# x in two blocks with x_quad and mask made on the chip, and the last two v tiles by columns

**Profile.** The page is one execution under the profiler, slowest core; times in us unless marked ns, Lnnn a source line. Parts: engine busy times, 40 slices in busy tenths (PEclk is TensorE's granted clock), DMA queues, the critical chain, the costliest instruction groups (busy, mean ns, idle before and its releaser), DMA issues. The chain is left out here.

```text
span 403.5 us, 4442 instructions; the slowest of 8 cores (398.0 to 403.5 us)
## 1 busy us (share of the span) xinstructions
PE 289.9 (72%) x1607; PEld 109.3 (27%) x1607; DVE 185.7 (46%) x518; ACT 72.0 (18%) x196; POOL 74.7 (19%) x93
## 2 busy tenths in 40 slices
PE   3879699999995565547572476788968748656665
PEld 1435464463331011213231322323312212211001
DVE  2271333510014002281879889999989744530001
ACT  1320223211021000002003242334124312210000
POOL 2000200000022000000141324233335642331000
PEclk9999799997999556665688555555589965555556
DMA  6999999999999999999999999999999999999992
GB/s 187 306 316 336 344 339 339 330 350 331 335 343 341 343 323 351 335 346 335 324 283 325 335 330 333 340 326 340 331 335 331 330 325 336 335 335 332 326 333 90
DMA packets 16750, 130.15 MB, mean 323 GB/s; under 512 B 2460, under 2 KB 3100, under 8 KB 5536
## 3 DMA queue, kind: packets, MB, share of 16 engines
q1 hardware_dynamic: 7352, 66.48, 49.2%
q0 software_dynamic: 9376, 63.38, 47.0%
HBM read 133.32 MB, written 0.26 MB: 331 GB/s over the span
## 5 line engine op out<-in xcount | busy, mean ns | idle before, releaser
L761 DVE CUSTOM_DVE_ANT_0 sq<-ring,psum 128x1024 f32<-128x1024 f32 x64 | 75.5, 1217 | 24.8 <-DMA ring<-in_peer_u,idx 22.6
L1096 PE MATMUL psum<-xt,ht 96*128 96x512 bf16 x128 | 57.4, 556 | 20.5 <-DVE dot L761 17.0
L1168 PE MATMUL psum<-ring,ht 128*32 128x512 f32 x248 | 52.0, 923 | 17.2 <-DMA ring<-in_peer_v,idx_v 16.9
L397 POOL DMA_INDIRECT ring<-in_peer_u,idx x32 | 30.3, 947 | 120.4 <-DVE idx L784 77.1
L394 POOL DMA_INDIRECT ring<-in_peer_v,idx_v x31 | 30.9, 998 | 54.6 <-DVE dot L761 24.4
L847 PE MATMUL psum<-ring,xt 128*32 128x256 f32 x256 | 25.5, 561 | 16.2 <-DMA ring<-in_w_pq 16.2
L988 PE MATMUL psum<-ring,ht 128*128 128x512 f32 x64 | 33.4, 646 | 0.0
L847 PE MATMUL psum<-ring,mixt 128*32 128x512 f32 x128 | 22.9, 859 | 12.9 <-DMA ring<-in_w_out 12.9
L1096 PEld LDWEIGHTS psum<-xt,ht 96*128 96x128 bf16 x128 | 9.3, 112 | 66.8 <-DVE dot L761 53.2
L873 PE MATMUL psum<-ring,ht 128*128 128x320 f32 x64 | 23.0, 484 | 0.0
L501 ACT ACTIVATE dot_act<-dot 128x1 f32<-128x1 f32 x32 | 9.4, 294 | 75.5 <-DVE dot L761 68.4
(11 more groups left out here) (234 smaller groups left out, 296.5 us busy)
## 6 DMA issues: line engine op xcount, KB each, us to landing
ring<-in_w_z SPq DMA_DIRECT2D x8, 2048.0 KB, 33.7
ring<-in_w_out SPq DMA_DIRECT2D x8, 2048.0 KB, 28.8
ring<-in_w_pq SPq DMA_DIRECT2D x7, 2048.0 KB, 43.6
ring<-in_w_lat SPq DMA_DIRECT2D x8, 832.0 KB, 20.6
ring<-in_w_uq SPq DMA_DIRECT2D x4, 768.0 KB, 26.7
xt<-in_xt SPq DMA_DIRECT2D x4, 512.0 KB, 13.0
ring<-in_w_ukv SPq DMA_DIRECT2D x2, 1024.0 KB, 26.3
ring<-in_w_pq SPq DMA_DIRECT2D x2, 1024.0 KB, 38.0
```

Of the source, the lines that this page charges most:

```text
L397: G.indirect_dma_start(ring[:, (G0 + g) % SLOTS, :], None, d["peer_u"], bass.IndirectOffsetOnAxis(idx[:, half, pair:pair + 1], 0)).then_in ...
L761: V.tensor_tensor_reduce(junk[:, cs], ring[:, use % SLOTS, cs], psum[:, 4 + 2 * a:6 + 2 * a, :].rearrange("p b n -> p (b n)"), 1.0, 0.0, A ...
L1096: ins = MM(bank[4 + j], pick_row[0:PARTS * T, n % PAIRS].rearrange("p a n -> p (a n)"), x_rows[0:PARTS * T, QC * j:QC * (j + 1)], start=Tr ...
L1168: ins = MM(psum[T * j:T * (j + 1), 2, :], coefs[:, n, :], w[:, :, j, :], start=n == 0, stop=n == TILES - 2)
```

**Timings so far.**

| what | us |
|---|---|
| median of 3 runs | 404.87 (404.59 to 405.49) |
| profiled execution, its own time | 405.34 |
| span of its slowest core (6) | 403.5 |
| spans of cores 0 to 3 | 401.6 to 402.4 |
| spans of cores 4, 5, 7 | 398.0 to 398.8 |
| TensorE busy | 289.9 (72% of the span) |
| DVE busy | 185.7 (46%) |
| DMA | 130.15 MB, mean 323 GB/s |

**Task.**

```python
h = rmsnorm(x, norm_mix_g)
z_a, c_q, c_kv, k_rope = jnp.split(h @ w_in, SPLIT_POINTS, axis=-1)
out_a = gmlp_mixer(z_a, ...)                       # gelu, rmsnorm, masked spatial matmul
out_b = mla_mixer(c_q, c_kv, k_rope, ...)          # allowed = key // 64 <= query // 64
x = x + jnp.concatenate([out_a, out_b], -1) @ w_out
xb = rmsnorm(x, norm_ffn_g)
u = u_tab[experts]; vv = v_tab[experts]            # rows of 2048 floats
a = gelu(einsum('thkd,td->thk', u, xb))
x = x + einsum('thk,thkd->td', g * a, vv)
```

**Change tried.** The first stage loads x in two blocks of 8 KB a partition and the latent blocks in pairs, with gains, quarter_rows and consts on ScalarE's queue. The mask is compared on the chip from a chunk row that the first matmuls spread; x by quarters is turned out of xt on TensorE, in place of a load. The last two v tiles come in five column pieces: both left halves, the right half of tile 30, two quarters of tile 31.

```diff
+HALF_PIECES = [(0, 2), (2, 2)]
+LAST_ORDER = [(TILES - 2, 0), (TILES - 1, 0), (TILES - 2, 1), (TILES - 1, 1), (TILES - 1, 2)]
-CONSTS, N_CONSTS = spans([("mask", SEQ), ("causal", T), ("rope_q", ROPE), ("rope_k", NB * ROPE)])
+CONSTS, N_CONSTS = spans([("causal", T), ("rope_q", ROPE), ("rope_k", NB * ROPE)])
@@ SyncE @@
-            for n in range(N_LAT):
+            for n in range(0, N_LAT, 2):
                 if n < 4:
-                    sp.dma_start(xt[:, 4 * n:4 * n + 4, :], d["xt"][:, 4 * n:4 * n + 4, :]).then_inc(xt_in[n], 16)
-                if n == 0:
-                    sp.dma_start(gains[:, :], d["gains"]).then_inc(S["gains_in"], 16)
-                    sp.dma_start(quarter_rows[0:QUADS, :], d["quarter_rows"]).then_inc(S["quarter_rows_in"], 16)
-                load(LAT0 + n, d["w_lat"][n], 2 * LAT)
-                if n == 4:
-                    sp.dma_start(consts[:, :], d["consts"]).then_inc(S["consts_in"], 16)
+                    at = n // 2
+                    sp.dma_start(xt[:, 8 * at:8 * at + 8, :], d["xt"][at]).then_inc(xt_in[at], 16)
+                at = LAT0 + n
+                sp.dma_start(ring[:, at:at + 2, :].rearrange("p s n -> p (s n)")[:, 0:4 * LAT], d["w_lat"][n // 2]).then_inc(slot_in[at], 16)
...
-            sp.dma_start(x_quad[:, :], d["x_quad"]).then_inc(S["x_quad_in"], 16)
@@ GpSimd, the gathers @@
-                if (what, tile) == ("v", TILES - 1):
-                    for i, (a, n) in enumerate(PIECES):
+                if (what, tile) == ("v", TILES - 2):
+                    continue
+                elif (what, tile) == ("v", TILES - 1):
+                    pool.wait_ge(*freed(G0 + g - 1 - SLOTS))
+                    for k, (m, i) in enumerate(LAST_ORDER):
+                        a, n = (HALF_PIECES if m == TILES - 2 else PIECES)[i]
@@ ScalarE @@
+            act.dma_start(gains[:, :], d["gains"]).then_inc(S["gains_in"], 16)
+            act.dma_start(quarter_rows[0:QUADS, :], d["quarter_rows"]).then_inc(S["quarter_rows_in"], 16)
+            act.dma_start(consts[:, :], d["consts"]).then_inc(S["consts_in"], 16)
...
             for c in range(4):
-                act.wait_ge(xt_in[c], 16)
+                act.wait_ge(xt_in[c // 2], 16)
+                if c == 0:
+                    act.wait_ge(S["mask_set"], 1)
                 A(sq[:, 4 * c:4 * c + 4, :], xt[:, 4 * c:4 * c + 4, :], ACT.Square).then_inc(S["sq_done"], 1)
+            act.wait_ge(S["x_quad_mm"], 1)
+            A(x_quad[:, :], bank[6], ACT.Copy).then_inc(S["x_quad_out"], 1)
             root(S_X, "x_mean", "x_root")
@@ DVE @@
             dve.wait_ge(S["gains_in"], 16)
+            dve.wait_ge(S["rows_spread"], 1)
+            V.tensor_scalar(mask[:, :], bank[6][:, 0:SEQ], gain("chunk"), NEG, ALU.is_gt, ALU.mult).then_inc(S["mask_set"], 1)
...
-            dve.wait_ge(S["v_used"], TILES - 1)
+            dve.wait_ge(S["v_used"], TILES - 2)
             step(V.tensor_tensor(x2[:, :], bank[2], x2[:, :], ALU.add))
             for i, (a, n) in enumerate(PIECES):
-                dve.wait_ge(S["v_used"], TILES + i)
+                dve.wait_ge(S["piece_used"], LAST_ORDER.index((TILES - 1, i)) + 1)
@@ TensorE @@
-            for m in range(2):
-                ins = MM(bank[4 + m], quarter_rows[0:QUADS, 0:P], quarter_rows[0:QUADS, P + m * QC:P + (m + 1) * QC], start=True, stop=True)
+            for m in range(3):
+                n = min(QC, N_ROWS - P - m * QC)
+                ins = MM(bank[4 + m][:, 0:n], quarter_rows[0:QUADS, 0:P], quarter_rows[0:QUADS, P + m * QC:P + m * QC + n], start=True, stop=True)
...
+            pe.wait_ge(S["mask_set"], 1)
             pe.wait_ge(S["patterns_set"], 1)
+            for k in range(KD):
+                j, m = divmod(k, 4)
+                ins = MM(psum[T * j:T * (j + 1), 6, m * P:(m + 1) * P], xt[:, k, 0:T], ident, start=True, stop=True)
+            ins.then_inc(S["x_quad_mm"], 1)
...
+            def add_last_pieces():
+                pe.wait_ge(S["coef_ready"], TILES)
+                for k, (m, i) in enumerate(LAST_ORDER):
+                    pe.wait_ge(*piece_in[k])
...
+                        for j in range(QUADS):
+                            ins = MM(psum[T * j:T * (j + 1), b, 0:n * FOURTH], coefs[:, m, :], w[:, a:a + n, j, :], start=not late, stop=late)
+                    ins.then_inc(S["piece_used"], 1)
```

More of the change, by code:

```diff
@@ L102 @@
 GAINS, N_GAINS = spans([
-    ("mix", KD), ("ffn", KD), ("qn", Q_RANK // P), ("kvn", KV_RANK // P), ("k", 1), ("bs", 2)])
+    ("mix", KD), ("ffn", KD), ("qn", Q_RANK // P), ("kvn", KV_RANK // P), ("k", 1), ("bs", 2), ("chunk", 1)])
 GAIN_ROWS, N_GAIN_ROWS = spans([("ffn", QC), ("v", GW // QUADS), ("q", QK), ("kr", ROPE)])
+N_ROWS = P + N_GAIN_ROWS + SEQ
 S_X, S_XQ, S_CQ, S_CKV, S_Q, S_V, S_X2 = slice(0, 2), slice(2, 3), slice(3, 4), slice(4, 6), slice(6, 8), slice(8, 9), slice(9, 10)
@@ L125, in build @@
         consts = sb("consts", [P, N_CONSTS])
+        mask = sb("mask", [P, SEQ])
         patterns = sb("patterns", [P, N_PATTERNS])
@@ L156, in build @@
         idx = sb("idx", [P, HALVES, PAIRS], U32)
-        idx_last = sb("idx_last", [P, len(PIECES)], U32)
+        idx_last = sb("idx_last", [P, 2, len(PIECES)], U32)
         gates = sb("gates", [P, HALVES, PAIRS])
@@ L200, in build @@
         x_rest, x_rows, ht2, qs, qst = cut(xt, [((D,), F32), ((D,), BF16), ((KD, T), F32), ((2, NKEYS), F32), ((2, P), F32)])
-        quarter_rows, = cut(sq, [((P + N_GAIN_ROWS,), F32)])
+        quarter_rows, = cut(sq, [((N_ROWS,), F32)])
         vatt, v, sums_junk = cut(sq, [((NB, GW), F32), ((GW,), F32), ((GW,), F32)])
@@ L225, in build @@
         S = {name: sem(name) for name in (
-            "gains_in consts_in quarter_rows_in rows_spread rows_set x_quad_in ws_in sub_in zeros_set ident_set patterns_set ws_masked sq_done sq_added ht_done w_used x_ss x_mean x_root "
+            "gains_in consts_in quarter_rows_in rows_spread rows_set ws_in sub_in zeros_set ident_set patterns_set ws_masked sq_done sq_added ht_done w_used x_ss x_mean x_root "
             "r_tok rq_mm rq_ready cq_out ckv_out cq_ss cq_tot lat_mean lat_root cq_n ckv_n kcat_ready lat_turned "
@@ L232, in build @@
             "idx_ready pick_row_set xb_ready dots acts coef_ready v_used y_ready y_sent dve_step pool_step "
-            "codes_set coefs_set hot_ready table_mm table_out turned_mm turned_out table_ready look_mm looked idx_v_ready tiles_hot "
+            "mask_set x_quad_mm x_quad_out piece_used codes_set coefs_set hot_ready table_mm table_out turned_mm turned_out table_ready look_mm looked idx_v_ready tiles_hot "
             "token_gates_set first_dots coef_set places_hot shares_ready shares_mm").split()}
-        xt_in = [sem(f"xt_in{c}") for c in range(4)]
+        xt_in = [sem(f"xt_in{c}") for c in range(2)]
         slot_in = [sem(f"slot_in{s}") for s in range(SLOTS)]
         last_in = [sem(f"last_in{s}") for s in range(2)]
-        piece_in = [sem(f"piece_in{s}") for s in range(len(PIECES))]
+        piece_sems = [sem(f"piece_in{s}") for s in range(3)]
         rows_in = [sem(f"rows_in{s}") for s in range(SLOTS)]
         def landed(n):
+            if n < UQ0:
+                n -= n % 2
             if n in PAIR_OF:
@@ L247, in landed @@
             return rows_in[(n - G0) % SLOTS], 16 * ((n - G0) // SLOTS + 1)
+        piece_in = [(s, 16) for s in piece_sems] + [landed(USE_OF["v", m]) for m in (TILES - 2, TILES - 1)]
         def freed(n):
@@ L386, in _ @@
                     pool.wait_ge(*landed(G0 + g - IN_FLIGHT))
-                if (what, tile) == ("v", TILES - 1):
-                    for i, (a, n) in enumerate(PIECES):
-                        G.indirect_dma_start(ring[:, (G0 + g) % SLOTS, a * QC:(a + n) * QC], None,
+                if (what, tile) == ("v", TILES - 2):
[4 more added lines that the diff above has]
+                        a, n = (HALF_PIECES if m == TILES - 2 else PIECES)[i]
+                        G.indirect_dma_start(ring[:, USE_OF["v", m] % SLOTS, a * QC:(a + n) * QC], None,
                                              d["peer_v"].rearrange("e (a n) -> (e a) n", a=4 // n),
-                                             bass.IndirectOffsetOnAxis(idx_last[:, i:i + 1], 0),
-                                             bounds_check=ABSENT * 4 // n - 1, oob_is_err=False).then_inc(piece_in[i], 16)
+                                             bass.IndirectOffsetOnAxis(idx_last[:, m - (TILES - 2), i:i + 1], 0),
+                                             bounds_check=ABSENT * 4 // n - 1, oob_is_err=False).then_inc(piece_in[k][0], 16)
                 elif what == "v":
@@ L542, in _ @@
             dve.wait_ge(S["gains_in"], 16)
+            dve.wait_ge(S["rows_spread"], 1)
+            V.tensor_scalar(mask[:, :], bank[6][:, 0:SEQ], gain("chunk"), NEG, ALU.is_gt, ALU.mult).then_inc(S["mask_set"], 1)
             for c in range(4):
-                dve.wait_ge(xt_in[c], 16)
+                dve.wait_ge(xt_in[c // 2], 16)
```

(61 more changed lines are left out.)

**Estimate beforehand.** The prediction took the kernel to be bound by its DMA stream. From 404.87 us it took 1.2 (bytes), 0.5 (start) and 0.8 (end), giving 402.4 us, range 401.0 to 404.3.

**Outcome.** The edit hardly moved the run time (-0.34%).

| | before | after |
|---|---|---|
| median of 42 runs each, us | 404.79 | 403.47 |
| ratio, 95% interval | | 0.9966 (0.9954 to 0.9978) |
| profiled execution, its own time, us | 405.34 | 401.86 |
| span of its slowest core, us | 403.5 (core 6) | 400.1 (core 0) |
| DMA of core 0, MB | 129.67 | 129.28 |

The change makes the kernel 0.34% faster, 1.4 us. The two profiled executions lie further apart than the medians, so spans of single executions are read here for where the time goes, not for how much.

What follows compares the result with a forecast made beforehand.

Steps and rivals of the forecast that it cites:

- Bytes: Whole DMA stream: dropping x_quad and the mask, less about 4 KB of added rows, moves 0.39 MB less, saving 1.2 us.
- The end: Last two tiles: left halves first let adds and the first store go early; last store starts about 0.8 us sooner.
- The start: First 10 us: fewer, larger transfers on SyncE's queue move 0.15 to 0.2 MB more, saving 0.5 us.
- 2 to 3 us of latency, which the queue depth hides: First stage to root of x: later weights, spread rows, transposes and copy add this delay, absorbed by transfers queued ahead.
- the strongest way to be slower: Later first stage delays ring slots, DMA runs dry once: 3 us back, gather pieces 1 us, about 405.9 us; slower 0.06.

**Why the prediction was right in direction and too large.**

The forecast was 402.4 us, 2.5 us faster, within 401.0 to 404.3. The kernel took 403.47 us, 1.4 us faster (0.9966, 0.9954 to 0.9978). The main cause that the runs show is the one named first: the DMA stream bounds the kernel, and the change moves 0.39 MB less, worth some 1.2 us. That the total fell inside the range is in part luck: the two steps that failed both made the forecast too fast, and of the runs behind the 0.9966 all but one had no core with a mean clock under 0.72; on a chip that had such cores the gain was gone (1.0004).

- **Bytes, forecast at 1.2 us: right, as far as the runs resolve it.** With four unused loads of 256 KB added, the changed kernel had 1.0047 (1.0024 to 1.0069) of the time of the kernel before. From 0.9966 that is 3.2 us for 1.05 MB, which makes 1.2 us of 0.39 MB, but the 0.9966 is from another set of runs. With the removed bytes put back alone it had 0.9986 (0.9968 to 1.0004) on the same chip as the four loads: most of the gain gone, though this interval by itself does not prove it. From there to 1.0047 the further 0.66 MB cost some 2.4 us, which makes about 1.5 us of 0.39 MB.

- **The end, forecast at 0.8 us: near, by the traces.** From the first matmul on the third tile from the end to the end of the span, the mean of eight cores was 8.8 to 8.9 us in four profiled executions with the old end and 8.1 to 8.5 us in seven with the new one: about 0.5 us less, half of it an earlier last add and half stores that no longer queue. Landings bound it: TensorE had waits of 0.2 to 0.6 us ahead of the pieces on the core profiled. With the new end alone the kernel had 0.9953 (0.9929 to 0.9976), at least 1.0 us: more than the traces show, and why is open. So the end may be worth as much as the bytes; the new first stage would then take that much back. On that same chip it did take some: with the new end, the new first stage and as many bytes as before, 0.9953 became 0.9986, though these intervals overlap.

- **The start, forecast to bring 0.5 us from 0.15 to 0.2 MB more in the first 10 us: this step failed.** The first 10 us moved 0.13 MB more, and the stream was 0.38 MB ahead at 30 us, but of the lead 0.15 MB was left at 150 us. That would still be 0.5 us at 335 GB/s, and no run shows it as a gain. With the whole new first stage, the late chain of the next point included, and all the old bytes the kernel had 1.0075 (1.0047 to 1.0104), and even the cores over a mean clock of 0.73 took 394.7 us where in the kernel before they took 394.4. How much of this is the order of the loads and how much the late chain was not separated, and where the lead goes at full clock was not found.

- **"2 to 3 us of latency, which the queue depth hides": this step failed too, on both counts.** The first stage ends 1.3 us later. Behind it, ahead of the root of x, stand sixteen small matmuls that turn x on the chip, the copy of their result, and a load of ScalarE's function table of 1.28 us, which now comes behind that copy: 4.1 us more. As the mean of eight cores the matmuls on w_z start at 74.7 us in place of 69.2, 5.5 us later, and a w_out block lands 19.5 us after its issue in place of 28.6. While the granted clock is at or near 1.00 (2.4 GHz) in most of this stage, what is left of the queue suffices: the stream of the changed kernel stays at 324 to 354 GB/s from 100 to 130 us, and the turns put into the kernel before cost nothing measurable (1.0010, 0.9987 to 1.0032). Where a core has 0.81, between the two levels, its matmuls take 698 ns in place of 592, the slots come free too late, and the DMA fell, on one core, to 239 GB/s at 110 to 120 us. On a chip where this hit two pairs of cores the whole change had 1.0004 (0.9968 to 1.0041), and cores with a mean clock under 0.72 were 4.0 us behind those over 0.73 (396.6 against 392.6 us); in the kernel before they were 0.4 us behind. With the turns moved into TensorE's gaps this lag was 0.5 us on another chip, and six cores at 0.81 kept their stream full. The kernel then had 0.9940 (0.9920 to 0.9961), which is not told from the 0.9962 (0.9936 to 0.9988) of the change with the turns in place on that chip. That the late chain is what empties the stream at the low clock is so supported by two chips, not by two kernels at that clock on one. So the strongest way to be slower, a DMA that runs dry behind the late first stage, was named in the prediction and does occur, on some cores of some executions.

The sum, by what was measured: 1.2 us of bytes and 0.5 us at the end make 1.7 us, against 1.4 measured; the start adds no gain that a run shows. The difference is within what the runs resolve (0.9954 to 0.9978 is 1.9 to 0.9 us), and the turns in the kernel before leave room for it (up to 0.3% slower).

**What to carry to other kernels.**

In a kernel that streams, price a change by its bytes first, and then look at how far the issue runs ahead of the use: the time from issue to landing is the reserve, and work put onto an early chain is paid from it, here first on the cores with the lowest clock (dry at 12.4 us, full at 14 us and more). When a load is replaced by work on the chip, put that work into an engine's gaps and not ahead of the first result that everything waits for, and look whether it moves a table load onto that chain. A lead early in a stream need not last (0.38 MB at 30 us, 0.15 at 150); read the bytes moved at several times.

**What the runs showed of the hardware.**

- In one execution of the changed kernel two pairs of cores (0 and 1, 4 and 5) had a granted clock of 0.81 at 110 to 120 us, in the w_z stage, and the other four 1.00, with the same work. Ahead of that stage, at 50 to 60 us, all eight had 0.66 to 0.75. The matmul of 128x512 took 698 ns at 0.81 and 592 ns at 1.00.
- Small transfers gained nothing from ScalarE's queue: gains, issued at 0.74 us beside the first large transfer of SyncE, landed 8.3 us after its issue, where it had been 3.2 us on SyncE's own queue behind one block of x, and the matmuls that spread the rows of quarter_rows started at 9.2 us in place of 5.8. The Trainium skill, "DMA: Bandwidth & Descriptors", section "Issuing engines are not separate DMA queues", states that transfers of all issuing engines interleave on the same 16 DMA engines; these rows agree.
- The same change gave 0.9966, 1.0004 and 0.9962 on three sets of runs, each against the kernel before on the same chips.
